# A decoder layer: the merge gates' sixteen weight tiles as one run of 512-column products, and the value tiles' place around a block inversion

## What was changed

- All 16 merge tiles are taken in one run, in place of the first two groups, and lie together in the stream (tiles 6 to 21; the tiles that stood ahead of the last two groups come up to 8 places later). A tile now holds 256 input rows of 512 of the 2048 columns, and the four tiles with the same input rows lie side by side. Strip g makes all 512 columns of group g in one product, so each strip fills a whole row of bank 7: 32 products of 512 columns in place of 128 of 128.
- The result is evacuated once (into a new 512-column buffer), turned with 4 transposes in place of 16, and folded once, by ScalarE. The two folds of VectorE go.
- In the places of the last two merge groups stand the value tiles 0 and 1, each whole and in banks 2 and 5. Value tile 0 stood after the products of q with the keys, and tile 1 in two halves, one just ahead of the inversion's products and one inside it. Value tiles 2 and 3 keep halves inside the inversion, each a place earlier.

```diff
--- before.py
+++ after.py
@@ -38,13 +38,13 @@
 
 N_K, N_V, N_Q, N_NK, N_NQ, N_CMP, N_Z, N_MERGE, N_AB, N_OUT, N_WQ, N_SK = 4, 4, 4, 4, 4, 4, 4, 16, 8, 8, 16, 2
 T_K = 0
-T_NK = (4, 5, 14, 15)
-T_MERGE = (6, 10, 32, 36)
+T_MERGE = 6
+T_NK = (4, 5, T_MERGE + N_MERGE, T_MERGE + N_MERGE + 1)
 T_Q = T_NK[-1] + 1
 T_NQ = T_Q + N_Q
 T_CMP = T_NQ + N_NQ
 T_Z = T_CMP + N_CMP
-T_V = T_MERGE[3] + N_MERGE // 4
+T_V = T_Z + N_Z
 T_B = T_V + N_V
 T_A = T_B + N_AB // 2
 T_OUT = T_A + N_AB // 2
@@ -99,8 +99,7 @@
 EARLY_PAIRS = 7
 
 GROUP_COLS = 512
-G_MERGE = (0, 1, 5, 6)
-G_Q, G_NQ, G_Z, G_B, G_A, G_OUT, G_WQ = 2, 3, 4, 7, 9, 11, 13
+G_Q, G_NQ, G_Z, G_B, G_A, G_OUT, G_WQ = 0, 1, 2, 3, 5, 7, 9
 
 F32 = mybir.dt.float32
 F32R = mybir.dt.float32r
@@ -212,6 +211,7 @@
         obT = xt[:, 1024:1024 + HP * QN].rearrange("p (k t) -> p k t", k=HP)
         own_h = hT[:, :, OWN:T]
         spare = at(28228, P)
+        mrow = at(11940, 4 * P)
         rowbuf = at(28228, 4 * P).rearrange("p (b c) -> p b c", b=2)
 
 
@@ -503,14 +503,23 @@
 
 
             project_part(6, T_NK[1], 4, KT).then_inc(sem("tiles_used"), 1)
-            rows(7, T_MERGE[0], own_h)
-            rows(4, T_MERGE[1], own_h)
-            to_columns(7, G_MERGE[0])
+            for t in range(KT // 2):
+
+                for group in range(4):
+                    arrived(T_MERGE + 4 * t + group)
+                for k in range(2):
+                    for group in range(4):
+                        w = slot(T_MERGE + 4 * t + group).rearrange("p (k c) -> p k c", k=2)
+                        m = mm(ps[QN * group:QN * group + QN, 7, :], own_h[:, 2 * t + k, :], w[:, k, :],
+                               start=(t == 0 and k == 0), stop=True)
+                m.then_inc(sem("tiles_used"), 4)
             pe.wait_ge(sem("am_evac"), 2)
             project(0, T_NK[2])
-            to_columns(4, G_MERGE[1])
+            pe.wait_ge(sem("merge_rows"), 1)
+            for j in range(4):
+                m = pe.transpose(bank(4, j * P, P), mrow[:, j * P:(j + 1) * P], ident)
+            m.then_inc(sem("merge_turned"), 1)
             project(2, T_NK[3])
-            pe.wait_ge(sem("merge_folded"), 1)
 
 
             for t in range(KT // 2):
@@ -544,6 +553,16 @@
                                start=(half == 0 and l < 4), stop=True)
                     m.then_inc(sem("tiles_used"), 1)
 
+            def v_tile(n, k0=0, k1=KT):
+
+                if k0 == 0:
+                    if n == 3:
+                        pe.wait_ge(sem("proj_evac"), N_K + N_NK + n)
+                    arrived(T_V + n)
+                m = project_part((2, 5, 6, 6)[n], T_V + n, k0, k1)
+                if k1 == KT:
+                    m.then_inc(sem("tiles_used"), 1)
+
             compress(0, 3)
             pe.wait_ge(sem("proj_evac"), 6)
             to_columns(6, G_NQ)
@@ -568,18 +587,17 @@
             m.then_inc(sem("gates_done"), 1)
             pe.wait_ge(sem("BT_in"), 1)
             compress(1, 1)
-            pe.wait_ge(sem("merge_folded"), 2)
+            pe.wait_ge(sem("merge_folded"), 1)
             rows(4, T_Z, own_h)
 
             pe.wait_ge(sem("cmp_ready"), 1)
             mm(bank(3, 0, 32), kcs, own_of).then_inc(sem("kcT_done"), 1)
-            rows(2, T_MERGE[2], own_h)
+            v_tile(0)
             to_columns(4, G_Z)
             pe.wait_ge(sem("cmp_ready"), 2)
             mm(bank(1, 0, DH)[0:32], own_of, vraw).then_inc(sem("vfold_done"), 1)
             pe.wait_ge(sem("s_evac"), 2)
-            rows(5, T_MERGE[3], own_h)
-            to_columns(2, G_MERGE[2])
+            v_tile(1)
 
 
             pe.wait_ge(sem("gates_evac"), 1)
@@ -595,7 +613,6 @@
             for g in range(G):
                 dims = slice(DH * g, DH * g + DH)
                 mm(bank((7, 4)[g], 0, 16), nq[dims, :, :], kcmpT[dims, 16 * g:16 * g + 16]).then_inc(sem("scores_done"), 1)
-            to_columns(5, G_MERGE[3])
 
 
             pe.wait_ge(sem("qT2_in"), 1)
@@ -614,27 +631,14 @@
                         m = pe.transpose(bank(7, (b * TT_ + i) * P, P), Sb[:, g, b, i * P:(i + 1) * P], ident)
                 m.then_inc(sem("pT_done"), 1)
 
-            def v_tile(n, k0=0, k1=KT):
-
-                if k0 == 0:
-                    if n:
-                        pe.wait_ge(sem("proj_evac"), N_K + N_NK + n)
-                    arrived(T_V + n)
-                m = project_part(6, T_V + n, k0, k1)
-                if k1 == KT:
-                    m.then_inc(sem("tiles_used"), 1)
-
-            v_tile(0)
-
 
             pe.wait_ge(sem("T16_in"), 8)
             pe.wait_ge(sem("pc_in"), 2)
             probs_turned(0)
-            v_tile(1, 0, 4)
             for g in range(4):
                 i, h0 = g // 2, HP * (g % 2)
                 pe.wait_ge(sem("AbT_ready"), g + 1)
-                pe.wait_ge(*[(sem("am_evac"), 5), (sem("cmp_ready"), 4), (sem("gates_fold"), 2), (sem("am_evac"), 5)][g])
+                pe.wait_ge(*[(sem("am_evac"), 5), (sem("cmp_ready"), 4), (sem("proj_evac"), N_K + N_NK + 1), (sem("am_evac"), 5)][g])
                 for q in range(HP):
                     m = mm(bank(g, q * P, P), AbT[:, i, h0 + q, :], Tm[:, i, h0 + q, :], start=(q == 0))
                 m.then_inc(sem("Y_done"), 1)
@@ -644,7 +648,7 @@
                 if g >= 2:
                     pe.wait_ge(sem("TT_ready"), g - 1)
                 else:
-                    pe.wait_ge(sem("gates_fold"), 3)
+                    pe.wait_ge(sem("proj_evac"), N_K + N_NK + 2)
                 for q in range(HP):
                     m = mm(bank(4 + g % 2, q * P, P), Yb[:, i, h0 + q, :], TT[:, i, h0 + q, :], start=(q == 0))
                 m.then_inc(sem("YTT_done"), 1)
@@ -660,7 +664,7 @@
                         b0 = slice(64 * pp, 64 * pp + 32)
                         m = mm(ps[b0, 2 * i, 32 * h:32 * h + 32], TT[b0, i, h, b0], ident[b0, b0], start=(h == 0))
                 m.then_inc(sem("T_done"), 1)
-            v_tile(1, 4)
+            v_tile(2, 0, 4)
             for i in range(TT_):
                 pe.wait_ge(sem("T_ready"), 1 + i)
                 for h in range(H):
@@ -673,7 +677,7 @@
                 pe.wait_ge(sem("p_weighted"), G + g + 1)
                 m = pe.transpose(bank(7, g * P, P)[0:32], pc_f[:, g, :], ident)
             m.then_inc(sem("pcT_done"), 1)
-            v_tile(2, 0, 4)
+            v_tile(2, 4)
             for i in range(TT_):
                 pe.wait_ge(sem("Y_evac"), 5 + i)
                 pe.wait_ge(sem("TT_ready"), 3 + i)
@@ -682,7 +686,7 @@
                         both, b0, b1 = [slice(64 * pp + a, 64 * pp + z) for a, z in ((0, 64), (0, 32), (32, 64))]
                         m = mm(ps[b0, 4 + i, 32 * h:32 * h + 32], Yb32[both, i, h, :], TT[both, i, h, b1], start=(h == 0))
                 m.then_inc(sem("YTT_done"), 1)
-            v_tile(2, 4)
+            v_tile(3, 0, 4)
 
             first, second = slice(0, 64), slice(64, P)
             for i in range(TT_):
@@ -690,14 +694,13 @@
                 for h in range(H):
                     m = pe.transpose(ps[first, 2 * i, 64 * h:64 * h + 64], TT[first, i, h, first], ident[first, first])
                 m.then_inc(sem("T_done"), 1)
-            v_tile(3, 0, 4)
+            v_tile(3, 4)
             for i in range(TT_):
                 pe.wait_ge(sem("T_ready"), 3 + i)
                 for h in range(H):
                     m = mm(ps[second, 1 + 2 * i, 64 * h:64 * h + 64], AT[first, i, h, second], Tm64[first, i, h, :],
                            start=(h == 0))
                 m.then_inc(sem("Y_done"), 1)
-            v_tile(3, 4)
             pe.wait_ge(sem("pcT_evac"), 1)
             for g in range(G):
                 mm(ps[tri_rows(g), 7, 0:P], vcs[0:32, :], pcT[0:32, g, :], stop=False)
@@ -950,23 +953,17 @@
 
             act.preload_act_table(ACT.Exp)
 
-            def merge_folded(j):
-
-                act.wait_ge(sem("columns_done"), G_MERGE[j] + 1)
-                act.activation(mg[:, 4 * j:4 * j + 4, :], bank((7, 4)[j], 0, 4 * QN).rearrange("p (j t) -> p j t", j=4),
-                               ACT.Copy).then_inc(sem("merge_folded"), 1)
-
             for j in range(1, N_NK):
                 tile_done(T_NK[j])
                 act.activation(nsaf[:, j, :], bank((5, 6, 0, 2)[j], 0, T), ACT.Copy).then_inc(sem("proj_evac"), 1)
                 if j == 1:
-                    tile_done(T_MERGE[0] + 3)
-                    rows_out(7, G_MERGE[0], 0.5)
-                    tile_done(T_MERGE[1] + 3)
-                    rows_out(4, G_MERGE[1], 0.5)
-                    merge_folded(0)
+                    tile_done(T_MERGE + N_MERGE - 1)
+                    act.activation(mrow, bank(7), ACT.Copy, scale=0.5).then_inc(sem("merge_rows"), 1)
                 if j == 2:
-                    merge_folded(1)
+                    act.wait_ge(sem("merge_turned"), 1)
+                    act.activation(mg.rearrange("p (g j) t -> p j g t", g=4),
```

(26 more changed lines are left out.)

## What the kernel has to compute

```
h = RMSNorm(x)
P = h @ W_in      # GDN q,k,v,z,beta,decay | NSA q, k/v of 3 branches, branch gates | merge gates gA, gB
yA = GatedDeltaNet(P) @ W_A
yB = NSA(P) @ W_B
x = x + (sigmoid(gA) * yA + sigmoid(gB) * yB) @ W_o
x = x + PEER(RMSNorm(x))      # top-16 of product keys per head, rows gathered from a table of experts
out = RMSNorm(x)
```

## Baseline

| | |
|---|---|
| measured, median of 3 | 280.75 us (279.41 to 283.03) |
| the profiled execution | 281.91 us, span 280.1 us on its slowest core (core 5), cores 270.6 to 280.1 us |
| PE busy | 187.1 us (67%) |
| DVE busy | 151.3 us (54%) |
| ACT busy | 69.0 us (25%) |
| POOL busy | 78.8 us (28%) |
| DMA | 78.36 MB, mean 280 GB/s |
| chain that ended last | PE 41%, DMA 31%, DVE 12%, issue 9%, ACT 3% |

### One profiled run, no edit

The page is one execution under the profiler, slowest core; times in us unless marked ns, Lnnn a source line. Parts: engine busy times, 40 slices in busy tenths (PEclk is TensorE's granted clock), DMA queues, the critical chain, the costliest instruction groups (busy, mean ns, idle before and its releaser), DMA issues.

```text
span 280.1 us, 5556 instructions; the slowest of 8 cores (270.6 to 280.1 us)
## 1 busy us (share of the span) xinstructions
PE 187.1 (67%) x2287; PEld 132.2 (47%) x2287; DVE 151.3 (54%) x403; ACT 69.0 (25%) x183; POOL 78.8 (28%) x81
## 2 busy tenths in 40 slices
PE   7499999799957999599898877043303653333333
PEld 7377897687645879478795665000000100000000
DVE  0614664799893543222633339484797854544462
ACT  1511358311254223334231101430203100000003
POOL 3510300491664300000000014635302854453000
PEclk9779999999999689979979999555555555555555
DMA  6799999559999999993607963999999999999980
GB/s 140 212 274 335 338 335 348 215 156 272 326 307 352 338 349 294 300 365 108 227 0 219 313 244 99 316 296 315 356 340 330 340 346 337 345 335 352 332 365 19
DMA packets 17706, 78.36 MB, mean 280 GB/s; under 512 B 2173, under 2 KB 2693, under 8 KB 13712
## 3 DMA queue, kind: packets, MB, share of 16 engines
q1 hardware_dynamic: 12096, 43.36, 47.5%
q0 software_dynamic: 5040, 34.14, 36.1%
q10 hardware_dynamic: 544, 0.50, 0.7%
HBM read 77.85 MB, written 0.14 MB: 278 GB/s over the span
## 4 chain that ended last, share of the span: by engine, by line
PE 41%; DMA 31%; DVE 12%; issue 9%; ACT 3%; POOL 2%; DVEq 0%; POOLq 0%
PE ps L365 38%; DMA arena<-in_experts,arena 21%; DMA ring<-in_stream 6%; DMA arena<-in_x 2%; DMA arena<-in_tokw 2%; POOL arena L1658 1%; DVE arena L1186 1%; PE ps L388 1%; DVE arena L1469 1%; DVE arena L1471 1%; DVE arena L1472 1%; DVE small L1240 0%; PE ps L415 0%; ACT L938 0%; ACT arena L906 0%
## 5 line engine op out<-in xcount | busy, mean ns | idle before, releaser
L365 PE MATMUL ps<-arena 128*32 128x256 f32 (+9 forms) x628 | 73.6, 418 | 48.2 <-DVE arena L1537 42.9
L365 PEld LDWEIGHTS ps<-arena 128*32 128x32 f32 (+4 forms) x628 | 42.5, 158 | 77.4 <-DVE arena L1537 67.1
L365 PE MATMUL ps<-ring,arena 128*32 128x128 f32 (+3 forms) x960 | 35.7, 284 | 30.0 <-DVE arena L1537 16.9
L365 PE MATMUL ps<-arena,ring 128*128 128x256 f32 x192 | 48.4, 406 | 0.6 <-ACT arena L907 0.6
L1552 DVE CUSTOM_DVE_ANT_0 arena<-arena 128x1024 f32<-128x1024 f32 x28 | 34.3, 1224 | 22.2 <-DMA arena<-in_experts,arena 22.2
L1658 POOL DMA_INDIRECT arena<-in_experts,arena x28 | 34.6, 1235 | 35.3 <-PE ps L365 21.6
L365 PEld LDWEIGHTS ps<-ring,arena 128*32 128x32 f32 (+1 forms) x960 | 25.5, 112 | 38.7 <-DVE arena L1537 20.5
L365 PEld LDWEIGHTS ps<-arena,ring 128*128 128x128 f32 x192 | 37.6, 202 | 7.2 <-ACT arena L907 1.1
L1120 ACT ACTIVATE arena<-arena 128x1 f32<-128x1 f32 x32 | 6.5, 204 | 70.7 <-DVE arena L1552 70.7
L1186 DVE SCALAR_TENSOR_TENSOR arena<-arena,small 128x256 f32<-128x256 f32 x24 | 11.6, 485 | 18.5 <-ACT arena L907 17.9
L1646 POOL COPY arena<-arena 128x1024 f32<-128x1024 f32 x1 | 1.2, 1165 | 47.5 <-DVE arena L1445 47.5
(11 more groups left out here) (266 smaller groups left out, 233.3 us busy)
## 6 DMA issues: line engine op xcount, KB each, us to landing
ring<-in_stream SPq DMA_DIRECT2D x72, 512.0 KB, 16.5
arena<-in_stream SPq DMA_DIRECT2D x6, 512.0 KB, 7.7
arena<-in_tokw SPq DMA_DIRECT2D x2, 592.0 KB, 6.0
arena<-in_x SPq DMA_DIRECT2D x2, 512.0 KB, 7.3
arena<-in_experts,arena POOLq DMA_INDIRECT x28, 18.6
cst<-in_consts ACTq DMA_DIRECT2D x1, 281.0 KB, 10.9
arena<-bias_scratch POOLq DMA_DIRECT2D x4, 64.0 KB, 6.4
msk<-in_masks POOLq DMA_DIRECT2D x1, 144.0 KB, 7.9
```

The source lines that it names most:

```text
L365: return pe.matmul(o, lhsT, rhs, start=start, stop=stop, skip_group_check=True)
```

## Expected

TensorE's order of work was taken to set the pace: merge and Z strips, then inversion, value projections as filler. Gains of 1.5 + 2 + 1.5 = 5 us, less about 0.5, took 280.75 to 276.3 us; range 272.5 to 280.5.

## On the chip

Change in run time: +2.2%.

The kernel after takes 284.47 us (median of 4 runs, 284.36 to 288.57) against 280.6 us (median of 4, 279.41 to 283.03). It was forecast 4.5 us faster and is about 4 us slower. The medians differ by 1.4%; the recorded ratio is 1.0217, with a 95% interval of 1.0148 to 1.0286, and it includes the execution of 288.57 us, in which two cores had a granted clock of 0.70 and 0.71.

What follows compares the result with a forecast made beforehand.

Steps and rivals of the forecast that it cites:

- The exposed chain: VectorE's chain from the scores to the weighted probabilities, left without filler by the moved half tile; costs up to 3 us.
- all new waits: Deduction in the sum for new exposed waits: about 0.5 us off the 5 us gained.
- A moved half tile: Half value tile moved from 102.08 us to ahead of the probabilities' transposes conserves work; one filler half fewer (1.99 us) in the inversion.
- The merge run: Merge products ahead of the inversion: sixteen tiles of 512 columns need about 7.0 us instead of 7.4.
- The waits for the stream: TensorE's idle time and slow clock from 84 to 92 us, one wait for a ring tile; 2 us back, not 6.
- the merge work: Merge ahead of the inversion: faster streaming, twelve transposes, three evacuations and two VectorE copies gone; some 1.5 us of TensorE time.
- its way to the slower side: Late value and Z tiles, TensorE idling some 6 us more at about 80 to 95 us, chain unhidden: 286.5 us.
- The gain inside the inversion: Inversion: one filler half fewer (1.99 us), part of which covered waits, and last value tile convolved earlier; 1.5 us gained.
- everything behind shifts with the inversion: Stages behind the inversion, to the expert gathers, shift with it; no separate size given.

## Afterwards

### Why the prediction was wrong

The kernel was forecast at 276.3 us and took 284.47, against 280.6 before.

**The main cause** is that both value tiles stand ahead of the q products, where they cover nothing. With this move alone, the merge gates left as they were, the kernel was slower by 1.1% (interval 0.4 to 1.9%); the medians of the full change differ by 1.4%. In the full change and in the move alone TensorE stands still 3.36 us ahead of the transposes of the probabilities, on each of eight cores; before, that wait was nought. VectorE needs this time from the scores to the weighted probabilities, and value tile 0 used to run meanwhile.

**The exposed chain was seen and not summed.** The prediction named the chain, priced it at up to 3 us and then put 0.5 us for all new waits into the sum. This is the first step that failed; the wait measured 3.36 us.

**A moved half tile was counted on one side alone.** This is the second. The prediction took 1.5 us of gain from the inversion, where one half of a value tile fewer is left, and nothing for that same half ahead of the inversion, where it now stands: 1.7 us, a whole tile of 3.72 in place of a half of 1.99. So it had the first inversion product 2.9 us earlier. By its own terms (1.5 and 2 us gained, 3 us exposed, 2 us for the half) it would have come 1.5 us later, and the 1.5 us of the inversion would have given just that back. It came 3.4 us later in the median core, 2.6 in the mean of the eight and 7.0 in the slowest, counted from the start of the merge products.

**The clock's answer to the wait was left out.** The inversion's first 64 records took 7.52 us on every core before and 8.4 to 10.0 us after, 9.6 in the median: 2.0 us more for the same work. The granted clock shows it: with half of sixteen tiles' bytes left out, a core ran at 1.00 from 84 to 91 us, then had 3.36 us idle and 0.60 from 91 to 98 us, which is for the most part the lower of the two levels, 1.2 GHz. "The default state is throttled, and activity releases the throttle", says the Trainium skill (TensorE: Matmul & The Clock Gate, Part 1); the trace agrees. With value tile 1 moved into the gap the 64 records took 7.53 us again on every core at full clock. The idle time and its shadow make 5.4 us together. This dip is a new one: value tile 0 met one before and after alike, with 5.5 us in the median core in place of 3.72.

**The merge run was sized well.** Forecast about 7.0 us for sixteen tiles, measured 7.07: a strip of 512 columns streams as well as four of 128 one after the other (before, eight tiles took 3.70 us). Twelve transposes and three evacuations are gone, as said.

**The waits for the stream.** The prediction had 2 us of idle time and slow clock back here, beside 1.5 us from the merge work. Value tile 0 starts 33.9 us behind the merge's start in the median core, where it started at 39.3, with 2.5 us of q work now behind it: about 3 us gained of these 3.5. But these gaps were for the most part no waits for the stream, as the prediction read them, and the idle time changed its name and not its size. Before, between the merge products and the inversion, pauses named "issue" added to 3.4 to 6.2 us on the eight cores and waits for loads to 0.4 at most; after, it was 0.4 to 2.1 and 1.7 to 5.5. Together that is 4.3 us in the median core before and 4.5 after. The slowest core came near what the prediction had named as its way to the slower side, with a chance of 0.05: its value tile 0 started at 36.8, after waits of 0.15, 1.00 and 2.06 us for tiles and at a lowered clock (6.55 us in place of 3.72), and the chain followed unhidden. With half the bytes of sixteen tiles left out, all waits for loads ahead of the inversion were gone, but most cores ran at a lower clock, and whether the slowest core's time would fall is open.

**The slowest core is not the mean core.** The mean core ended at 274.6 us before, at 279.1 with the value tiles moved alone and at 274.8 with the full change, and the slowest at 279.6, 283.1 and 282.6 (means over the five, five and three executions with all cores at full clock; the three of the full change are from another series of runs). So the merge run seems to give the mean core back what the moved tiles cost it (7.6 us less of the pauses told of below, against some 3.6 us of waits for loads that were not there before), and the slowest core next to nothing, because the cores drift apart: from first to last they lie 6.2 to 16.3 us apart in the executions before, 7.9 to 10.6 with the move alone and 16.1 to 18.6 with the full change. The first gather of expert rows began between 161.9 and 169.3 us on the eight cores before, between 164.9 and 171.7 with the move alone and between 156.0 and 174.1 after. The spread goes with the merge run; whether late tiles make it was not shown.

**The gain inside the inversion was real.** Forecast 1.5 us; the median core came from first inversion product to state products in 30.6 us where it had taken 32.8, the slowest in 29.6 against 34.6, although the first products were 1 to 2 us slower. A filler half less is 2.0 us, work that moved and was not saved. The rest is pauses named "issue": inside the inversion they added to 0 to 3.14 us before, 2.0 in the median core, and after, seven of eight cores had none. With the value move alone they added to 1.4 us in the median core, and the 2.2 us were not gained.

**The pauses named "issue" go with instruction loads.** Before and with the move alone, pauses of up to 4.41 us stand at the same places on most cores, 324, 450, 578, 827 and 953 records behind the merge's start, so some 126 apart or twice that. The profile's DMA queues (queue, kind: packets, MB, share of 16 engines) show a queue for instructions, before and after:

```profile
q8 instruction: 18, 0.29, 0.4%
q8 instruction: 16, 0.26, 0.4%
```

The packets of this queue are 16 KB each. On core 5 before, three of them landed at 82.7, 89.5 and 117.5 us, and the pauses of 3.26, 1.46 and 3.14 us ended at 84.11, 90.85 and 118.79. Over the eight cores all 42 pauses of over 0.6 us from 50 us on ended 1.0 to 1.6 us behind such a landing. The Trainium skill (Runtime: NRT & Kernel Launch, Instruction fetch mechanics) says that engines fetch instructions in blocks by a DMA of their own, mostly hidden. The blocks are in the trace, but here they are not hidden: the pauses of over 0.6 us between 50 and 175 us add to 9.7 us in the median core before, 9.6 with the move alone and 2.1 with the full change, which has 2095 matmul records on TensorE where the kernel before has 2287. No run changed the instruction loads alone; the timing is the evidence.

**Not everything behind shifts with the inversion.** The slowest core lost 2.9 us again between the state products and the first gather (9.00 us for 56 records that take 5.82 at the full clock and took 7.42 before, and pauses of 0.83 and 2.10 us), and its gathers were 2.4 us shorter.

**A repair that moves the wait.** Value tile 1 between the q-key products and the transposes took the 3.36 us away. But ScalarE, which works in program order, stood 6.47 us at the evacuation of value tile 0, and the exponentials and the copy of q behind it came late: a new wait of 1.87 us, and tile 1 in the dip with 5.41 us. The time was 284.83 us; as the slowest core had a clock near 0.73 in three of four executions, this can't price the repair.

**What stays open.** What the merge run is worth by itself: with the value tiles back at their old places at least four cores were near 0.73 in every execution. There the wait for VectorE was gone, the first inversion product came 47.8 us behind the merge's start at a capped clock of 0.81, against 49.8 for the full change at the full clock, and the mean core was 3 to 5 us earlier than cores at the same clock before. Why the cores drift apart is open too.

### What to carry to other kernels

A piece of independent work between a product and the result that comes back from another engine is a cover; before moving it, read how long that engine's chain is and put the whole of it into the sum, with the slower clock of the products that follow the gap. Work that moves from one stage to another is taken off one sum and put on the other. When filler moves, look at the in-order engine that evacuates it too: what stands behind the evacuation moves as well. And judge a change by the slowest core: here the mean core ended as early as before (274.8 against 274.6 us) and the slowest 3.0 us later.

### What the runs showed of the hardware

- Idle time of 3.36 us on TensorE, after a stretch at clock 1.00, was followed by a stretch at 0.60, and 64 records took 9.11 us in place of 7.52.
- On cores with a mean granted clock near 0.73 the clock in long busy stretches was 0.81, where the others had 1.00. The Trainium skill (TensorE: Matmul & The Clock Gate, Why this matters for your kernels) tells to "expect the 13/16 clock" with three or more cores of a die busy; 13/16 is 0.81, and the trace agrees for these cores. In other executions all eight cores were busy at 1.00, and in some only two of a die's four busy cores were at 0.81.
- All 42 pauses of TensorE of over 0.6 us from 50 us on that the profile names "issue" ended 1.0 to 1.6 us behind the landing of a 16 KB packet of the instruction queue; the longest was 4.41 us.
- Four strips of 32 output partitions with 512 columns each stream as densely as with 128: 32 products in 7.07 us, against 64 in 3.70.
